# A diffusion layer on eight cores: three weight loads go ahead of the cached keys and the bias table

## The diff under test

The token is gone, so that kvB is queued as soon as its place is free, and qB0 moves in the list ahead of (2, 1). The first modulation block (2, 0), which stands between the two, is queued with them; (2, 1) still waits for the place of vA0.

```diff
-             ("c", 0, 2, E_AT), ("c", 0, 3, s2), ("vA0", WX_AT), ("kvB", s2), (2, 0), (2, 1), ("qB0", s0), (2, 2), ("qB1", s2), (2, 3),
+             ("c", 0, 2, E_AT), ("c", 0, 3, s2), ("vA0", WX_AT), ("kvB", s2), (2, 0), ("qB0", s0), (2, 1), (2, 2), ("qB1", s2), (2, 3),
...
-                    p.w_add("in%d%s" % (g, e[0]), "in", e[0], 16, e[1], ("S",) if e[0] == "kvB" else ())
+                    p.w_add("in%d%s" % (g, e[0]), "in", e[0], 16, e[1])
...
     def tables(_):
         go_on.extend((cache_A(1, 0, 194, 0), cache_B(198, 196, 1)))
         p.add("bias_load", 0)
-        p.mark("S")
```

## The computation

```python
h = rms_norm(x, g_pre) * (1 + scale1) + shift1     # scale, shift, gate = silu(cond) @ w_mod + b_mod
qa, ka, va, qb, kb, vb = project(h, w_in)          # one product, 2048 x 4608
# latent tokens: group A sees a window with a bias, and all cached keys, in one softmax
s_nb  = where(col_valid, qa @ k_rows * scale + bias(rpb), NEG_INF)
s_ctx = qa @ cache_a_k * scale
oa = softmax([s_nb, s_ctx]) @ [v_rows, cache_a_v]
ob = attend(rope(rms_norm(qb)), [cache_b_k, rope(rms_norm(kb))], [cache_b_v, vb])
x = x + gate1 * rms_norm(concat(oa, ob) @ w_out)
x = x + gate2 * rms_norm(conv_ffn(rms_norm(x) * (1 + scale2) + shift2))
```

## Baseline

| what | value |
|---|---|
| time, median of 3 runs | 3093.32 us (3092.64 to 3093.57) |
| the profiled execution's own time | 3091.45 us |
| its span on the slowest core | 3089.9 us |
| spans of the eight cores | 3068.5 to 3089.9 us |
| TensorE matmul busy | 2866.0 us, 93% |
| chain that ended last | PE 83%, DMA 6%, DVE 4%, ACT 3%, issue 3% |
| GpSimd's queue (software_dynamic) | 263.48 MB, 48.9% of 16 engines |

### Its profile

One profiled execution on the slowest core, in us unless ns is written; L12 is line 12 of the kernel. 1 busy time (PEld: TensorE's weight loads), 2 busy tenths in 40 slices (PEclk: granted clock), 3 DMA queues, 4 the chain that ended last, 5 costly groups with the idle time before them and its releaser, 6 DMA issues.

```text
span 3089.9 us, 40681 instructions; the slowest of 8 cores (3068.5 to 3089.9 us)
## 1 busy us (share of the span) xinstructions
PE 2866.0 (93%) x15170; PEld 1385.8 (45%) x15468; DVE 1285.4 (42%) x1952; ACT 997.5 (32%) x1707; POOL 157.6 (5%) x263
## 2 busy tenths in 40 slices
PE   2878899899999999999998989989999999999997
PEld 1334455544444444444444444544444444444443
DVE  2135632735531443443435255435440443443444
ACT  3046776634222210210235155344322220220223
POOL 0003500000000000000000000000000000000001
PEclk9899999999999999999999999999999999999998
DMA  9988757546345345357356865565434335325348
GB/s 213 169 144 145 124 89 124 97 156 150 62 79 106 69 83 102 69 89 123 69 110 154 158 130 100 120 166 146 97 67 94 70 65 101 69 57 101 69 75 109
DMA packets 55030, 333.69 MB, mean 108 GB/s; under 512 B 5238, under 2 KB 26662, under 8 KB 30262
## 3 DMA queue, kind: packets, MB, share of 16 engines
q0 software_dynamic: 23856, 263.48, 48.9%
q1 hardware_dynamic: 30982, 67.60, 6.6%
HBM read 533.68 MB, written 44.07 MB: 187 GB/s over the span
## 4 chain that ended last, share of the span: by engine, by line
PE 83%; DMA 6%; DVE 4%; ACT 3%; issue 3%; POOL 0%; SPq 0%; DVEq 0%; ACTq 0%; POOLq 0%
PE PS L1228 39%; PE PS L1242 17%; PE PS L1055 7%; PE PS L1202 7%; PE PS L1052 3%; DMA M<-xs 2%; PE PS L1182 1%; PE PS L1164 1%; PE PS L964 1%; DMA yp<-M 1%; DMA M<-w_mod 1%; PE PS L975 1%; DMA sak<-M 1%; DMA M<-xp 1%; DMA sbk<-M 1%
## 5 line engine op out<-in xcount | busy, mean ns | idle before, releaser
L1228 PE MATMUL PS<-M 128*128 128x512 bf16 x5518 | 1213.8, 380 | 15.4 <-ACT M L1442 5.6
L1228 PEld LDWEIGHTS PS<-M 128*128 128x128 bf16 x5632 | 551.1, 98 | 676.2 <-issue 15.1
L1242 PE MATMUL PS<-M 128*128 128x512 bf16 x2756 | 611.9, 381 | 3.4 <-issue 0.4
L1824 DVE SCALAR_TENSOR_TENSOR M<-PS,taps,M 128x1023 f32<-128x1023 f32 (+1 forms) x176 | 225.4, 1281 | 767.8 <-ACT M L1453 767.8
L1453 ACT ACTIVATE M<-PS,taps 128x1024 f32<-128x1024 f32 x176 | 211.7, 1204 | 935.8 <-PE PS L1228 935.8
L1242 PEld LDWEIGHTS PS<-M 128*128 128x128 bf16 x2816 | 276.0, 98 | 334.4 <-issue 8.0
L1055 PE MATMUL PS<-M 128*128 128x512 bf16 x1479 | 383.3, 386 | 17.8 <-DMA M<-w_in 5.6
L1827 DVE SCALAR_TENSOR_TENSOR M<-PS,taps,M 128x1023 f32<-128x1023 f32 (+1 forms) x176 | 225.5, 1281 | 18.7 <-DVE M L1824 0.5
L1202 PE MATMUL PS<-M 128*128 128x512 bf16 x1000 | 224.0, 382 | 3.6 <-ACT M L1410 1.2
L1844 DVE TENSOR_TENSOR M<-PS,M 128x512 f32<-128x512 f32 x192 | 126.8, 686 | 234.9 <-PE PS L1242 226.4
L1055 PEld LDWEIGHTS PS<-M 128*128 128x128 bf16 x1536 | 143.2, 99 | 134.8 <-issue 28.3
(11 more groups left out here) (184 smaller groups left out, 2007.7 us busy)
## 6 DMA issues: line engine op xcount, KB each, us to landing
M<-w_up POOLq DMA_DIRECT2D x40, 2048.0 KB, 15.4
M<-w_mod POOLq DMA_DIRECT2D x24, 2048.0 KB, 20.3
M<-w_down POOLq DMA_DIRECT2D x32, 1408.0 KB, 11.5
M<-w_in POOLq DMA_DIRECT2D x18, 2048.0 KB, 19.7
M<-xs SPq DMA_DIRECT2D x16, 1024.0 KB, 10.3
M<-w_out POOLq DMA_DIRECT2D x8, 2048.0 KB, 16.8
M<-xp SPq DMA_DIRECT2D x16, 1024.0 KB, 7.2
ys<-M SPq DMA_DIRECT2D x8, 1024.0 KB, 5.3
```

The costliest lines, as they stand in the source:

```text
L1228: m = e.matmul(out=bank(pb + tb), lhsT=W[:, c, hf * nw + ci * 128:hf * nw + (ci + 1) * 128], rhs=hT[:, c, tb * 512:(tb + 1) * 512], start= ...
L1242: m = e.matmul(out=bank(b), lhsT=gT[:, k, t * 128:(t + 1) * 128], rhs=W[:, k, :], start=k == 0, stop=k == 10)
L1824: e.scalar_tensor_tensor(out=a3[:, :, 1:ln], in0=p3[:, :, 0:ln - 1], scalar=taps[:, 0, ch:ch + 1], in1=a3[:, :, 1:ln], op0=ALU.mult, op1=A ...
```

## A guess before measuring

TensorE's in-order stream was taken as the bound: three loads end at 206.4 us, caches about 211, table about 217, score 221.7 to 225 against 214.55, losing 7 to 14 us; 3103.5 us expected, 3098 to 3109 in 8 of 10.

## On the chip

The kernel now needs 0.67% more time.

| what | before | changed |
|---|---|---|
| median, first comparison (11 executions each) | 3094.16 us | 3114.78 us |
| ratio, first comparison | 1 | 1.0067 (95%: 1.0036 to 1.0098) |
| profiled execution's own time | 3091.45 us | 3100.08 us |
| its span, slowest core | 3089.9 us | 3098.6 us |
| median, repeat on one chip | 3090.75 us (25 executions) | 3104.23 us (9) |

The kernel is slower. The ratios leave disturbed executions out and the medians do not, so the sizes are read from the ratios: 0.67% of 3094.16 is 20.7 us (11 to 30), 0.40% of 3090.75 is 12.4 us (8 to 17).

What follows compares the result with a forecast made beforehand.

Steps and rivals of the forecast that it cites:

- the likeliest 10.5: At the first window score: mask and score more likely at 225 us, against 214.55 before; 7 to 14 us lost.
- The path: Before the first window score: table lands at about 217 us, mask adds 4.7, score at 221.7 earliest, more likely 225.
- The queue lands in order: GpSimd's load queue: loads land in issue order, so caches and bias table wait behind kvB, (2, 0) and qB0.
- The rival: Queue shares its engines among waiting loads: caches and table near 201.5 us, time stays 3093; within 0.2% given 0.18.
- 11.6 us for 2 MB: Queue time per 2 MB load, from table landing at 201.5 to kvB's at 213.1; three loads, 34.8 us.
- Gives nothing back: Later loads, after the score: issued by the products' ends, they shift along and recover none of the 7 to 14 us.
- kvB's earlier landing buys nothing: At the kvB product: no gain from kvB landing earlier, since score and mask stand right behind its first matmuls.

## Looking back

### Why the prediction was right in direction and cause, and too small in size

The prediction said that three weight loads of 2 MB would go ahead of the cached keys and the bias table in GpSimd's queue, that TensorE would wait for the table, and that 7 to 14 us would be lost, 3103.5 us with a range of 3098 to 3109. The measured ratio was 1.0067 (1.0036 to 1.0098), 20.7 us on 3094.16, with a median of 3114.78 us. Two things in the sum were too small: a 2 MB load was put at 11.6 us of queue and measured 13.3, which makes the wait some 3 us longer than the likeliest 10.5; and executions in which a group of cores runs at a lower clock were put at nothing, which brought the first comparison from about 12 us to 20.7 and out of the range.

- **The cause was right.** The main cause of the slowdown is that the cached keys and the bias table land late, behind the loads of kvB, (2, 0) and qB0: the keys 30.5 us after their issue instead of 6.4, the table 35.6 instead of 13.7. The first window score stands behind both in the engines' order and runs at 225.65 us instead of 214.55 on core 0; counted from the products at which the last of the three loads is let go, it is 13.1 us later on the mean of the cores. With only the token taken away, so that two loads instead of three stood ahead, the keys took 17.3 us and the table 23.2, the score ran at 215.68 and the ratio was 1.0000 (0.9989 to 1.0011). One load more ahead is the difference between no loss and the whole loss, because there was room for two: before the change the queue stood empty from vA0's landing at 171.6 us to the caches' issue at 184.8, and keys that had landed at 191.7 were first used at 204.2, when TensorE was done with vA0. That is 26 us, an estimate from these four times, for loads of 13 us each.
- **The path was right only in part.** The forecast added the mask to the table's landing. In the trace most of the delay comes through the keys: TensorE waits 11.4 us for them and turns them at 213.28, and VectorE's steps that follow from them end at 219.42; before the change they ended at 209.81 and the mask began at once. The mask now waits only 1.5 us more for the table (1.1 to 2.3 over the eight cores), so with the keys as late as they are, a table on time would have saved no more than that.
- **"The queue lands in order" held.** Every load that GpSimd issued in this stretch landed in the order of its issue. The Trainium skill's page "DMA: Bandwidth & Descriptors", section "SWDGE vs HWDGE vs iDMA", states that only one queue is allocated for the copies that GpSimd issues, drained packet by packet; the trace agrees, with landings at 169.7, 183.4, 196.3, 209.6, 213.2 and 220.8 us in the order of issue. The rival, a queue that shares its engines among the waiting loads, would have had the table near 201.5.
- **The step that was mis-sized: 11.6 us for 2 MB.** It was taken from the gap between two landings, the table's and kvB's. The three loads took 13.3 us each (169.7 to 209.6). The engines were not slower: they moved 168 GB/s in that gap before and 170 GB/s during the three loads. But in the gap the queue moved only 1.95 MB, where a load has 2.10, so a part of kvB had gone before the table landed; and during the three loads 0.35 of 6.78 MB belonged to SyncE's small loads. Counted from the corrections' products, at 168.64 us before and 166.01 after, the queue reached the caches after 43.6 us where 37.8 was forecast, the table landed after 54.8 instead of 48.4, and the score ran after 59.6 where 53.1 was called the earliest and 56.4 more likely. So the score came 13.7 us late on this core, still within the forecast 7 to 14.
- **"Gives nothing back" failed, slightly.** On core 0 the shift falls from 11.05 to 8.02 us at the wait for (2, 3): it and qB1 have both landed 25.2 us after the issue of (2, 3) instead of 28.2. Over the cores about 1.2 us come back (from 13.1 us at the score to 11.9 at the first load of the up-projection). Why those loads are faster was not tried.
- **"kvB's earlier landing buys nothing" held**: with the token alone taken away the 5.6 us wait for kvB turned into a 7.2 us wait for the mask, and the time did not move.
- **The term that was missing, and that stays open.** Five of the nine executions that the ratio counts took 3100.1 to 3107.4 us, on the mean 3104.0, which is 11.3 above the mean of the seven of the kernel before (3092.7); the median of the nine is 3107.4. Measured once more, the same kernel gave 1.0040 (1.0025 to 1.0054), 12.4 us. Both are the forecast's size and agree with the 11.9 us read from the traces. The other four took 3114.8 to 3135.4 us; in them every core longer than 3104 us had a mean granted clock of 0.962 to 0.973, and no core at 0.975 or more took over 3103.1. Filling most of the idle time with matmuls raised the granted clock between 200 and 260 us from 0.80 to 0.94 and left the time at 1.0037 (1.0023 to 1.0051), and one such execution had four cores at 0.955 to 0.962 and took 3157.0 us. With qB0 alone moved, and the score on time, one took 3106.9 with four cores at 0.968 to 0.975. So such a group of cores can come without the longer idle time. None of the 23 executions of the kernel before that the ratios count took over 3096.4 us, so a link to the change is not ruled out either; the excess over about 12 us is not explained.

Moving qB0 alone, with the token kept, cost 1.0015 (1.0002 to 1.0028): the score stayed on time, but (2, 1) came behind qB0 and TensorE waited for two modulation blocks, 10.2 us on its slowest core (one, 6.7 us, on the same core before). Neither part alone accounts for the loss of both; the order does most of its harm only once the token no longer holds it behind the tables.

### What to carry to other kernels

A load that is wanted soon and is small must not stand behind large ones in the same queue: write down, for each load, when it can be issued, what is ahead of it and when its first reader is ready. "As soon as its place is free" is no gain for a load that nobody waits for, and what it passes pays for it. How many loads may pass is counted from the slack of what is passed and from the time in which the queue would have stood empty: here two were free and the third cost 12 us.

### What the runs showed of the hardware

SyncE's small loads suffered on most cores with GpSimd's queue full, though they are issued by another engine: on core 0 ropeR, bmodr and gmodr, 256 KB each, issued between 160 and 165 us, took 8.7, 8.9 and 9.0 us before and 18.3, 31.3 and 43.7 us in the changed kernel. Over the eight cores they took 7.8 to 11.7 us before, 6.9 to 9.3 with the order alone changed, 7.9 to 38.7 with the token alone taken away, and 6.9 to 44.4 in the changed kernel, where core 2 was spared (6.9, 7.2 and 8.6). Nothing waited for them here, and why the cores differ was not tried.
